# First loads in a chain, memory norm inside a convolution block, and a new order of an output pass

**Profiler page.** The page is one execution under the profiler, slowest core; times in us unless marked ns, Lnnn a source line. Parts: engine busy times, 40 slices in busy tenths (PEclk is TensorE's granted clock), DMA queues, the critical chain, the costliest instruction groups (busy, mean ns, idle before and its releaser), DMA issues.

```text
span 2932.9 us, 48896 instructions; the slowest of 8 cores (2898.2 to 2932.9 us)
## 1 busy us (share of the span) xinstructions
PE 2827.0 (96%) x18810; PEld 1776.5 (61%) x18810; DVE 951.1 (32%) x2000; ACT 487.1 (17%) x1380; POOL 403.6 (14%) x723
## 2 busy tenths in 40 slices
PE   4999999999999999999989898999999999999997
PEld 1556666666666666666656554566666666666664
DVE  1424434441312213122171567554131221312116
ACT  2213202200010000000032554320000000000014
POOL 0012201000000100001001766300001000000100
PEclk8999999999999999999999999999999999999999
DMA  8464547244174451634214522623416354162513
GB/s 197 84 105 80 101 62 136 44 84 90 32 152 70 93 90 24 114 57 93 45 22 89 92 46 41 128 51 73 73 30 115 58 87 73 30 115 44 101 29 123
DMA packets 80856, 232.40 MB, mean 79 GB/s; under 512 B 11680, under 2 KB 26592, under 8 KB 80608
## 3 DMA queue, kind: packets, MB, share of 16 engines
q0 software_dynamic: 60624, 204.79, 40.2%
q1 hardware_dynamic: 20000, 24.41, 2.9%
HBM read 424.80 MB, written 11.11 MB: 149 GB/s over the span
## 4 chain that ended last, share of the span: by engine, by line
PE 93%; DVE 2%; DMA 1%; issue 1%; ACT 1%; SPq 1%; DVEq 0%; POOL 0%; ACTq 0%; POOLq 0%
PE bank L683 89%; DMA sbe_rx<-xe 1%; PE bank L816 1%; ACT sbe_rc L886 1%; DVE sbe_rx L1066 1%; DVE bank L1091 0%; PE bank L703 0%; SPq L1378 0%; ACT sbe_rn L886 0%; PE bank L753 0%; PE bank L748 0%; SPq L1385 0%; DVE sbe_ra L1069 0%; PE bank L783 0%; PE bank L712 0%
## 5 line engine op out<-in xcount | busy, mean ns | idle before, releaser
L683 PE MATMUL bank<-sbe_ra,sbe_rs 128*128 128x364 bf16 (+2 forms) x5840 | 972.0, 318 | 9.5 <-ACT sbe_ra L886 6.6
L683 PE MATMUL bank<-sbe_rb,sbe_rs 128*128 128x364 bf16 (+1 forms) x4608 | 779.1, 319 | 6.5 <-DVE sbe_rb L1069 6.5
L683 PEld LDWEIGHTS bank<-sbe_ra,sbe_rs 128*128 128x128 bf16 x5840 | 569.7, 98 | 342.1 <-issue 23.1
L683 PEld LDWEIGHTS bank<-sbe_rb,sbe_rs 128*128 128x128 bf16 x4608 | 450.4, 98 | 268.4 <-issue 15.4
L1066 DVE TENSOR_TENSOR sbe_rx<-sbe_rx,bank 128x364 f32<-128x364 f32 (+1 forms) x768 | 407.0, 531 | 423.9 <-PE bank L683 414.6
L886 ACT ACTIVATE sbe_rc<-bank 128x364 f32<-128x364 f32 (+5 forms) x332 | 154.1, 466 | 1858.3 <-PE bank L683 1858.3
L683 PE MATMUL bank<-sbe_rb,sbe_rc 128*128 128x364 bf16 (+2 forms) x2048 | 370.5, 318 | 0.0
L683 PE MATMUL bank<-sbe_ra,sbe_rc 128*128 128x364 bf16 (+2 forms) x1888 | 343.1, 317 | 0.0
L1066 DVE TENSOR_TENSOR sbe_rb<-sbe_rc,bank 128x364 bf16<-128x364 f32 (+2 forms) x180 | 90.1, 506 | 576.5 <-PE bank L683 570.5
L683 PEld LDWEIGHTS bank<-sbe_rb,sbe_rc 128*128 128x128 bf16 x2048 | 200.2, 98 | 116.0 <-issue 0.2
L1066 DVE TENSOR_TENSOR sbe_ra<-sbe_rc,bank 128x364 bf16<-128x364 f32 x132 | 70.2, 532 | 578.5 <-PE bank L683 578.5
(11 more groups left out here) (141 smaller groups left out, 1276.9 us busy)
## 6 DMA issues: line engine op xcount, KB each, us to landing
sbe_rs<-w_down POOLq DMA_DIRECT2D x55, 512.0 KB, 6.1
sbe_rs<-w_gate POOLq DMA_DIRECT2D x46, 512.0 KB, 7.5
sbe_rs<-w_up POOLq DMA_DIRECT2D x41, 512.0 KB, 8.6
sbe_rs<-conv_w_in POOLq DMA_DIRECT2D x37, 512.0 KB, 8.8
sbe_rc<-w_gate POOLq DMA_DIRECT2D x28, 512.0 KB, 9.0
sbe_rc<-w_up POOLq DMA_DIRECT2D x28, 512.0 KB, 7.2
sbe_rc<-w_down POOLq DMA_DIRECT2D x22, 512.0 KB, 7.0
sbe_rs<-w_out_a POOLq DMA_DIRECT2D x32, 320.0 KB, 4.2
```

What stands on the lines that cost most here:

```text
L683: i = e.matmul(out, lhsT=lhs(k), rhs=rhs(k), start=k == 0, stop=k == n - 1)
```

**Timings so far.**

| | before |
|---|---|
| median of 3 runs | 2932.4 us (2931.07 to 2934.71) |
| profiled execution, its own time | 2934.64 us |
| its span (core 0, the slowest) | 2932.9 us |
| spans of the even cores 0, 2, 4, 6 | 2932.9, 2927.0, 2928.5, 2929.3 us |
| spans of the odd cores 1, 3, 5, 7 | 2900.2, 2898.2, 2904.4, 2899.5 us |
| TensorE busy over the span | 2827.0 us (96%) |
| VectorE, ScalarE, GpSimd busy | 951.1, 487.1, 403.6 us |

**Reference program.**

```python
mkv = rmsnorm(mem_prompt, norm_mem[i]) @ w_mem_kv[i]      # keys and values of the memory
hp = rmsnorm(xp, norm_mix[i])
# layer 0
z = h @ w_in                      # b | c | u | qm
ext = jnp.concatenate([conv_prev, c * u], axis=1)
conv = sum(w_conv[k] * ext[:, k:k + t] for k in range(CONV_WIDTH))
out = jnp.concatenate([b * conv, cross_attention(qm, mk, mv)], axis=-1) @ w_out
# layer 1
a = swa_prompt(q, k, v, sinks)
op = jnp.concatenate([a, cross_attention(qm, mk, mv)], axis=-1) @ attn_w_out[j]
# both
xp = xp + op
xp = xp + swiglu(rmsnorm(xp, norm_ffn[i]), w_gate[i], w_up[i], w_down[i])
```

**Change tried.**

- The first tile of x is loaded ahead of the gain vector, and the loads of the second and third tile each wait for the third quarter of the tile before. The weight loads 1 to 7 each wait for a quarter of a tile (`AFTER_X`) instead of five of them for the whole first tile.
- The query products of the first two tiles come first, and the norms of the second and third tile stand between and behind them; the third tile's queries come after two convolution tiles.
- The memory norm, which stood by itself ahead of block 2, is spread over block 2: two squares (and the sums that follow them) behind each product. The memory key products move behind block 3.
- The second layer's output pass takes tiles 0 and 1 for the first four output chunks, then tile 2, and each of its products waits only for those attention units that touch its tile.

```diff
--- before.py
+++ after.py
@@ -20,6 +20,7 @@
 GROUPS = [(0, 4)] + [(4 + 8 * k, 8) for k in range(5)]
 NQ = 8
 XTOK, YTOK = 1154, 1088
+AFTER_X = [(0, 1), (0, 3), (1, 1), (1, 3), (2, 0), (2, 1), (2, 3)]
 
 
 class Core:
@@ -210,6 +211,15 @@
             self.apply(*self.pending.pop(0))
 
 
+def touches(core, u, tile):
+
+    if "t0" in u:
+        return u["t0"] < tile[1] and tile[0] < u["t0"] + 128
+    if "i" in u:
+        return core.main + 128 * u["i"] < tile[1] and tile[0] < core.main + 128 * u["i"] + 128
+    return core.samp < tile[1]
+
+
 def make_plan(core):
     p = Plan(core)
     even = core.ns > 0
@@ -232,18 +242,21 @@
     def cwin(ci):
         return [("cin", 12 + ci), ("cin", 24 + ci), ("cin", ci)]
 
-    def conv_tile(ci, ti):
+    def conv_tile(ci, ti, after=lambda k: None):
         p.entry("C", 2, (ci, ti))
         p.dense(("cc", ci, ti), 16, ("cin", 12 + ci))
+        after(0)
         p.dense(("cu", ci, ti), 16, ("cin", 24 + ci))
         p.step("cy", ci, ti)
+        after(1)
         p.dense(("cb", ci, ti), 16, ("cin", ci))
-
-    def conv(ci, pool="c"):
+        after(2)
+
+    def conv(ci, pool="c", after=lambda k: None):
         p.use(pool, cwin(ci))
         p.step("cbegin", ci)
         for ti in range(3):
-            conv_tile(ci, ti)
+            conv_tile(ci, ti, lambda k: after(3 * ti + k))
         p.step("cend", ci)
 
     def mem_k(l, h):
@@ -264,22 +277,31 @@
     p.use("ce", [("cin", 36 + h) for h in range(4)] + cwin(0))
     norm_now(("n0", 0))
     p.step("cbegin", 0)
-    for ti in range(3):
-        for h in range(4):
-            p.dense(("qm", ti, h), 16, ("cin", 36 + h))
-        if ti < 2:
-            norm_now(("n0", ti + 1))
-        conv_tile(0, ti)
+    for h in range(2):
+        p.dense(("qm", 0, h), 16, ("cin", 36 + h))
+    norm_now(("n0", 1))
+    for h in range(2, 4):
+        p.dense(("qm", 0, h), 16, ("cin", 36 + h))
+    for h in range(4):
+        p.dense(("qm", 1, h), 16, ("cin", 36 + h))
+    norm_now(("n0", 2))
+    conv_tile(0, 0)
+    conv_tile(0, 1)
+    for h in range(4):
+        p.dense(("qm", 2, h), 16, ("cin", 36 + h))
+    conv_tile(0, 2)
     p.step("cend", 0)
     p.step("consts")
     p.pools["G"] = [0, 1, 2, 3]
     conv(1, "y")
-    norm_now(("m0",))
-    for ci, hs in ((2, (0, 1)), (3, (2, 3))):
-        p.use("c", [("wmk", 0, h) for h in hs])
-        for h in hs:
-            mem_k(0, h)
-        conv(ci)
+    conv(2, "c", lambda k: [p.square(("m0",), c) for c in range(2 * k, min(2 * k + 2, 16))])
+    p.root(("m0",))
+    for c in range(16):
+        p.apply(("m0",), c)
+    conv(3)
+    p.use("c", [("wmk", 0, h) for h in range(4)])
+    for h in range(4):
+        mem_k(0, h)
     p.use("e2", [("wmv", 0, h) for h in range(4)])
     mem_v(0)
 
@@ -408,10 +430,13 @@
     p.load_feed(order, 12 if even else 14)
     for c in (14, 15, 2, 3, 4, 5, 6, 7, 8, 9, 10, 11):
         l1_q(c)
-    p.until(half - 1)
-    p.half = p.n0 + half - 1
     p.every = 15
-    pass1(1, T1)
+    p.use("c", [("wo1", 1, d) for d in range(16)])
+    for ds, tis in (((0, 1, 2, 3), (0, 1)), ((0, 1, 2, 3), (2,)), (range(4, 16), (0, 1, 2))):
+        for d in ds:
+            for ti in tis:
+                p.until(max(k for k in range(half) if touches(core, order[k], T1[ti])))
+                p.dense(("p1", 1, d, ti), 10, ("wo1", 1, d))
     ws = [("wo2", 1, k) for k in range(6)]
     p.use("b", ws)
     p.pools["G"], p.pools["N"] = [0, 1], [2]
@@ -659,6 +684,10 @@
 
             a, b = T1[ti]
             return max(u["n"] for u in units if (u["kind"] == "self" and MAIN + 128 * u["i"] < b) or (u["kind"] == "sself" and SAMP < b))
+
+        def first_half(ti):
+
+            return max(u["n"] for u in units if u.get("l", 1) == 1 and not u.get("gp") and touches(core, u, T1[ti]))
 
         def stored(q, l):
             if not even:
@@ -836,7 +865,7 @@
                 elif kind == "p1":
                     l, d, ti = s[1:]
                     (a, b), w, M = (TB, T1)[l][ti], W(("wo1", l, d), (10, 128)), MIX[l]
-                    q.wait_ge(("out", ("PV", NC0 - 1 if l == 0 else p.half)))
+                    q.wait_ge(("out", ("PV", NC0 - 1 if l == 0 else first_half(ti))))
                     if l == 0:
                         q.wait_ge(("out", ("cb", 5, 2)))
                     group(s, bk(s)[:, 0:b - a], 10, lambda k: w[:, k, :], lambda k: M[:, KSET[k], a:b], [("wo1", l, d)])
@@ -947,8 +976,6 @@
                         q.wait_ge(("x", nid[1], c // 4))
                     elif nid[0] == "m0":
                         q.wait_ge(("mem", c // 4))
-                        if c == 0:
-                            q.wait_ge(("mm", ("cb", 1, 2)))
                     else:
                         q.wait_ge(("out", feat(nid, c)))
                     i_, old = p.ring["sq" + nm["bufs"], (nid, c)]
@@ -1176,6 +1203,8 @@
                     a, b = nm["tile"]
                     q.wait_ge(("gvec",))
                     q.wait_ge(("root", nid))
+                    if nid[0] == "m0":
+                        q.wait_ge(("mm", ("cb", 1, 2)))
                     done(stt(dst_of(nid)[:, c, a:b], src_of(nid)[:, c, a:b], gvec[:, nm["gi"], c:c + 1], root_of(nid)[:, :b - a], ALU.mult, ALU.mult), "dve_h", s)
                 elif kind == "pair":
                     nid, c = s[1:]
@@ -1264,8 +1293,8 @@
                 fam = sl.rstrip("0123456789")
                 if qi >= NQ:
                     q.wait_ge(("w", p.queue[qi - NQ]))
-                if qi in range(2, 7):
-                    q.wait_ge(("x", 0, 3))
+                if 0 < qi <= len(AFTER_X):
+                    q.wait_ge(("x",) + AFTER_X[qi - 1])
                 if p.prior[k] is not None:
                     q.wait_ge(("mm", p.ends[p.prior[k]][0]))
                 elif fam in ("a", "aa"):
@@ -1380,12 +1409,14 @@
             for s in p.steps:
                 kind = s[0]
                 if kind == "start":
+                    xload(0)
                     done(e.dma_start(out=gvec[:], in_=gvec_d.rearrange("p (a b) -> p a b", a=7)), "gvec", ("gvec",), 16)
-                    xload(0)
+                    q.wait_ge(("x", 0, 2))
+                    xload(1)
                     done(e.dma_start(out=convw[:], in_=convw_d.rearrange("p (a b) -> p a b", a=12)), "convw", ("convw",), 16)
                     if even:
                         done(e.dma_start(out=sT, in_=sconv.rearrange("p (a b) -> p a b", a=12)), "sT", ("sT",), 16)
-                    xload(1)
+                    q.wait_ge(("x", 1, 2))
                     xload(2)
                     done(e.dma_start(out=sinks[:], in_=sinks_d[:, :]), "sinks", ("sinks",), 16)
                 elif kind == "consts":
```

**After the run.** The edit saved 0.6% of the run time.

The changed kernel takes 2915.14 us (median of 4 runs, 2912.25 to 2916.28) against 2932.64 us of the kernel before (2931.07 to 2934.71): 17.5 us less, ratio 0.994, 95% interval 0.9927 to 0.9953.

A forecast was written before the change was run, and what follows sets the result against it. The prediction took TensorE to bound the kernel and summed head, memory norm and output pass as 2932.4 - 16 + 1 - 4 = 2913.4 us. It predicted 2914 us, range 2905 to 2924, with 0.9 for faster by over 0.2%.

The forecast's parts named there:

- TensorE bounds the kernel: Whole kernel: TensorE is busy 96% of the span, so wins or losses where it idles reach the end almost whole.
- The head's course: Head: first x tile about 5 us earlier, second lands near 42 us, pause of 20 us becomes about 6.
- The 7 us for the squares of the third tile: Head, cost side: tile 2's norm starts only after eight more query products; its squares then take some 7 us.
- The head's sum: Start to the end of the first convolution block: 16 us saved, after the costs of norm and VectorE pacing.
- The memory norm, spread over convolution block 2, loses 1 us: Memory norm: 15.5 us less 1.7 saved, against 15 us for new stops and slower products; 1 us lost.
- the price put on the longer ones: Memory norm: each of three stops of about 2 us costs 1.7 us more through slower products behind it.
- The output pass wins 4 us: Start of the output pass: the stop of 1.96 us and the slow products behind it go, 4 us saved.

**Why the prediction was right, and where its terms were off.**

The main cause of the 17.5 us: the second tile of x lands some 22 to 24 us earlier (its last quarter at 41.5 to 43.7 us on the even cores, 64.3 to 67.2 before), because eight weight transfers no longer go out together while it is on its way. In the kernel before, GpSimd issues them between 28.3 and 32.5 us on core 0; now only two go out between the landing of the first tile and that of the second. With the whole change in place but those waits taken out again, the tile landed at 64.6 to 65.8 us, the kernel took 2930.5 to 2933.0 us, the time of the kernel before, and convolution block 1 began at 123.9 us instead of 105.4 (means of the even cores). That the loads of the x tiles are chained as well does not bring the gain by itself; whether it is needed was not tried.

The Trainium skill says, in "DMA: Bandwidth & Descriptors", section "Queues, rings and completion order", that each DMA engine goes round the queues that have work for it, packet by packet. The traces agree as far as they reach: x and the weights are issued from two engines and go through two queues; with eight weights put in flight at 27 to 31 us the tile's last quarter landed at 64.6 us on core 0, with them held back at 43.5 us, and the DMA share between 20 and 60 us was near 1.0 both times. No run here shows the single turns.

Point by point:

- That TensorE bounds the kernel, so that what is won in the head reaches the end. Right. Head, norm and last stretch (layer 1's values to the end) sum to 17.5 us of the 17.7 that the even cores' spans lost, and the 1345 us between moved by 0.2 on average.
- The head's course: first tile 5 us earlier, second near 42 us, TensorE's pause for it from 20 us to about 6. Nearly right: dense work begins 3.7 us earlier, three quarters of the second tile are there at 39.9 us and the last at 43.5, the pause is 7.2 us. The 7 us for the squares of the third tile were put on the cost side, but TensorE stopped as long for them before (87.6 to 94.8 us, and 64.5 to 71.8 after).
- The head's sum, 16 us saved. Right on core 0 (15.5 us), too large for the four even cores (12.7). The terms as written do not add up to 16: 5 and 14 us won, 7 and 2 lost, make 10, and 17 without the 7 that were there before. Core 0 shows 3.7 us from the earlier start and 12.7 from the shorter pause, less 0.9 for dense work that takes longer. The sum was also read from core 0 alone, which reached block 1 later than its peers before (119.4 against 117.0 to 118.2) and earlier after (103.8 against 104.5 to 106.9). In that execution the slowest span after the change is that of core 2, whose head won 10.1 us. Put in alone, the chained loads with the waits of the weights give 8.8 us of the 12.7, and the new order 3.9 more; with the old loads the same order loses 6.9 us.
- The memory norm, spread over convolution block 2, loses 1 us. This step failed: put in alone it won 3.1 us in its stretch, and 2.7 us in the whole change. The stops were forecast well (three of 1.2 us and three of about 2; measured 1.13, 0.91, 0.91 and 1.67, 1.68, 1.87). What failed was the price put on the longer ones, 1.7 us each for a fallen clock, taken from another place. The clock stayed at 1.00 in five stretches of 6 us from 126 to 156 us, and only the sixth shows 0.72. So the new form costs 8.2 us of stops and some 2 us of slow matmuls, where the old one lost 13.8 (the 15.5 us from the last product ahead of it to full use behind it, less 1.7 for the sums that stay).
- The output pass wins 4 us: the stop of 1.96 us and the slow products behind it. About right in size and wrong in one part. Counted from the last stop ahead of the pass that both kernels have, the pass won 3.7 us (2.8 when put in alone); the whole last stretch shows only 2.1, because the unchanged part ahead of the pass took 1.6 us longer in that execution. The stop went, but the first 20 products of the pass are as slow as before (4.94 us against 5.06, 3.24 at full speed), with no stop at all ahead of them. The stop had been taken for what slowed them; the windows of the kernel before show the clock at 0.52 from 1757 us on, ahead of the stop that began at 1761.7. Where the 1.7 us beside the stop come from stays open.

The head was put 3.3 us too high, the norm 3.7 too low, and 1.6 us were lost ahead of the pass by variation, so 2914 us came close to 2915.1 partly by luck: the errors cancel.

The part left on the table: the sums of the memory norm stand directly behind a product that ScalarE must evict first (0.47 us), or behind one that needs a product on VectorE (0.53) and a scaled copy on ScalarE (0.60), ahead of the square that the sum waits for. Put into the kernel before with six buffers in place of two, so that each sum comes at least one product later, the spread norm made that kernel 2920.2 us against 2933.3, and its stretch 12.1 us shorter (3.1 with two buffers). This was not tried together with the rest of the change.

**What to carry to other kernels.**

At a start where all DMA engines are full, rank the transfers by when they are needed, and let the later ones wait for the landing of the urgent ones; look for the tile that everything waits for, and count what was issued just before it lands. An order of work pays only with the loads that feed it: the same order lost 6.9 us with one and won 3.9 with the other, so test the parts singly and in pairs. When small matmuls of a norm are put between large products, keep a product between each square and its sum (9.0 us here). Read a term that decides on all the cores that can be the slowest, not on one, and cut a stretch right ahead of what was changed, so that the variation of unchanged work in front of it does not go into the figure.

**What the runs showed of the hardware.**

The granted clock did not follow the longest single stop. The windows view of core 0, the kernel before, around its memory norm (columns: the stretch, its length, for TensorE matmuls, TensorE weight loads, VectorE, ScalarE and GpSimd the busy us and number of instructions, then granted clock, DMA share and GB/s):

```profile
141.00:146.00 5.00, 2.73 (x13) 0.96 (x10) 1.65 (x4) 3.32 (x10) 0.20 (x1) 1.00 0.00 0
146.00:151.00 5.00, 2.71 (x8) 0.83 (x8) 0.02 (x1) 3.25 (x9) 0.00 (x0) 0.51 0.00 0
151.00:158.00 7.00, 6.04 (x18) 1.85 (x19) 6.40 (x16) 0.00 (x0) 0.00 (x0) 0.50 0.00 0
```

and the kernel after, where its stops lie:

```profile
132.00:138.00 6.00, 4.33 (x29) 2.60 (x28) 2.26 (x4) 2.04 (x5) 0.00 (x0) 1.00 0.00 0
...
144.00:150.00 6.00, 4.56 (x31) 3.03 (x32) 2.03 (x4) 2.04 (x5) 0.00 (x0) 1.00 0.01 3
```

Before, gaps of 0.35 to 0.46 us between pairs of short sums were followed by the 1.2 GHz level (0.51); after, stops of 1.67 and 1.68 us between products of 16 matmuls left the full 2.4 GHz. At the start of the output pass the lower level was there without any idle time directly ahead of the products, 1.7 us behind a stop of 0.94 us. It is not there in every execution: on core 0 of the run with the whole change but without the waits of the weights, the same products behind the same stop took

```profile
1756.96 3.26 PE L712 MATMUL bank<-sbe_ra,sbe_rs 128*128 128x364 bf16 x20
```

where core 0 of the whole change took 4.94 us, and from that stop to the end it took 1173.1 us, 1.7 less than the 1174.8 there: what the lower level cost in this place.

The first 16 of the 32 memory key products behind the norm in the kernel before (from 151.61 us, 9.01 us in all) were slow for another reason as well: they go one each 0.40 us, the pace of VectorE's multiplications (16 in 6.42 us).

The even cores also differ among themselves in the head by 3 us (103.8 to 106.9 us after the change) with the same program, and so does one core from execution to execution (core 0 with the old head: 117.1 to 120.8 us in four). Why was not looked into.
